# A first expert unit in two dead buffers, earlier gelu reads and a new chunk order in a hybrid mixer and MoE layer

## The edit

Four things change.

- `PLAN`: the four chunks of `GT2` come behind those of `GL` and `GA` instead of ahead of them.
- The first unit of expert 0 is loaded into `z_lru` and `z_k`, mixer buffers that are free by then, behind six other expert units and ahead of the loads that wait for `WO`. The ring holds the units from the second one on, so that all unit numbers move by one unit. `b_e1`, `h_rows` and the junk outputs of the squares of y move to other buffers; the row of `GT2` is stored ahead of those squares and is spread after the first four experts.
- The first four experts are straight code on every engine, and the loop runs seven times. In the straight part each expert load waits for its own slot, where before all waited for the last vector chunk first.
- ScalarE reads gelu chunks 6 and 7 ahead of `exps(1)`, `gate_powers(1)` and `prob_t(1)`.

```diff
@@ -57,7 +57,7 @@
 N_ADA_A = KT
 G1, SH2, SC2, GT2 = range(4)
 PLAN = ("LX0 LX1 LX2 LX3 G10 G11 QC0 G12 QC1 G13 SH20 QC2 SH21 SH22 QC3 SH23 KC SC20 VC SC21 GATES0 SC22 SC23 "
-        "LY0 LY1 LY2 GATES1 LY3 GT20 GT21 GT22 GT23 GL0 GL1 GL2 GL3 GA0 GA1 GA2 GA3 WO0 WO1 WO2 WO3").split()
+        "LY0 LY1 LY2 GATES1 LY3 GL0 GL1 GL2 GL3 GA0 GA1 GA2 GA3 GT20 GT21 GT22 GT23 WO0 WO1 WO2 WO3").split()
 
 
 def chunks(name, count=4):
@@ -78,6 +78,8 @@
 
 
 MIXER_USED = used(MIXER_CHUNKS - 1)
+AHEAD = 2
+FIRST, FIRST_USED = MIXER_CHUNKS - AHEAD, MIXER_USED - AHEAD
 E1_CHUNKS, E2_CHUNKS = KT, KT // 2
 EXPERT_CHUNKS = E1_CHUNKS + E2_CHUNKS
 UNROLL = 4
@@ -207,8 +209,9 @@
         ux = v3(z_h, 0, TT, D)
         u_t = v3(z_attn, 0, KT, T)
 
-        b_e1 = z_lru[0:2 * EXPERTS, 1024:2048]
-        h_rows = z_lru[:, 0:512]
+        b_e1 = z_t[0:2 * EXPERTS, 512:1536]
+        h_rows = z_c[:, 1024:1536]
+        ahead = z_lru, z_k
         hsel = v4(z_attn, 0, 4, 2, BLOCK)
         g_c, u_c, s_g = (z_attn[:, 512 * i:512 * (i + 1)] for i in (1, 2, 3))
         act_t = v4(z_q, 0, 4, 2, BLOCK)
@@ -221,7 +224,7 @@
         pick = v3(z_t, 0, TT, BLOCK)
         bias_pick = z_t[0:2 * EXPERTS, 256:256 + BLOCK]
         fin = v3(z_lru, 0, TT, D)
-        junk_y, junk_x1 = (v3(z, 0, 2, 512) for z in (z_t, z_c))
+        junk_y, junk_x1 = (z_t[:, 0:512], z_c[:, 1024:1536]), v3(z_c, 0, 2, 512)
         last_junk = z_c[:, 0:1024]
 
 
...
@@ -282,18 +285,21 @@
 
         def wait_expert_unit(eng, r, m, turn):
 
-            n = MIXER_CHUNKS + r * EXPERT_CHUNKS + m
+            n = FIRST + r * EXPERT_CHUNKS + m
             assert n % 2 == 0
             eng.wait_ge(landed[n % RING], turn * (16 * TURNS) + 16 * loads(n))
 
         def expert_slot(r, m):
-            return (MIXER_CHUNKS + r * EXPERT_CHUNKS + m) % RING
-
-        def all_experts(eng, body, pool=None):
+            return (FIRST + r * EXPERT_CHUNKS + m) % RING
+
+        def all_experts(eng, body, pool=None, between=None):
 
             groups = EXPERTS // UNROLL
-            with eng.Fori(0, groups) as q:
-                body(q, q, None)
+            body(0, 0, None, first=True)
+            if between is not None:
+                between()
+            with eng.Fori(0, groups - 1) as q:
+                body(q + 1, q + 1, None)
             eng.wait_ge(rank_done, 1)
             more = eng.value_load(more_i[0:1, 0:1], min_val=0, max_val=PASSES - 1)
             with eng.If(more > 0):
@@ -378,20 +384,36 @@
             w_e1 = a["w_e1"][0].rearrange("e (j p i) n -> e j p (i n)", i=2, p=P)
             w_e2 = a["w_e2"][0].rearrange("e (j p i) n -> e j p (i n)", i=4, p=P)
 
-            def experts(turn, q, p):
+            def load_ahead():
+
+                sp.wait_ge(merged, KT)
+                sp.wait_ge(sh2_turned, 1)
+                sp.wait_ge(rows_out_2, 16 * 4)
+                for i in range(2):
+                    sp.dma_start(ahead[i][:, :], w_e1[0, 0][:, SLOT * i:SLOT * (i + 1)]).then_inc(ahead_landed, 16)
+
+            def experts(turn, q, p, first=False):
                 for r in range(UNROLL):
                     for m in range(0, EXPERT_CHUNKS, 2):
-                        n = MIXER_CHUNKS + r * EXPERT_CHUNKS + m
-
-                        sp.wait_ge(chunk_used, turn * (UNROLL * EXPERT_CHUNKS) + (n - MIXER_CHUNKS + MIXER_USED - RING + 2))
+                        n = FIRST + r * EXPERT_CHUNKS + m
+                        if first and n < MIXER_CHUNKS:
+                            continue
+                        if first and n == MIXER_CHUNKS + 12:
+                            load_ahead()
+                        if first and n - RING in VECTOR_CHUNKS:
+                            sp.wait_ge(vector_used, VECTOR_CHUNKS.index(n - RING + 1) + 1)
+                        elif first:
+                            sp.wait_ge(chunk_used, used(n - RING + 1) if n - RING < MIXER_CHUNKS else n - MIXER_CHUNKS + MIXER_USED - RING + 2)
+                        else:
+                            sp.wait_ge(chunk_used, turn * (UNROLL * EXPERT_CHUNKS) + (n - MIXER_CHUNKS + MIXER_USED - RING + 2))
                         unit = ring[:, n % RING:n % RING + 2, :].rearrange("p i n -> p (i n)")
+                        e = slice(r, r + 1) if first else bass.ds(q * UNROLL + r, 1)
                         if m < E1_CHUNKS:
-                            src = w_e1[bass.ds(q * UNROLL + r, 1), m // 2].rearrange("e p n -> (e p) n")
+                            src = w_e1[e, m // 2].rearrange("e p n -> (e p) n")
                         else:
-                            src = w_e2[bass.ds(q * UNROLL + r, 1), (m - E1_CHUNKS) // 2].rearrange("e p n -> (e p) n")
+                            src = w_e2[e, (m - E1_CHUNKS) // 2].rearrange("e p n -> (e p) n")
                         sp.dma_start(unit, src).then_inc(landed[n % RING], 16)
 
-            sp.wait_ge(vector_used, len(VECTOR_CHUNKS))
             all_experts(sp, experts)
 
 
...
@@ -760,15 +782,19 @@
                     for k in range(KT):
                         if k == 0:
                             pe.wait_ge(hsel_done, done + 1)
-                        if k % 2 == 0:
+                        early = first and r == 0 and k < AHEAD
+                        if early:
+                            pe.wait_ge(ahead_landed, 16 * 2)
+                        elif k % 2 == 0:
                             wait_expert_unit(pe, r, k, turn)
-                        w = ring[:, expert_slot(r, k), :]
+                        w = ahead[k] if early else ring[:, expert_slot(r, k), :]
                         for b in range(2):
                             for c in range(2):
                                 mm = pe.matmul(ps[64 * c:64 * (c + 1), 4 + b, :], hsel[:, k % 4, k // 4, :],
                                                w[:, b * D + 512 * c:b * D + 512 * (c + 1)], start=False, stop=(k == KT - 1),
                                                tile_position=(0, 64 * c))
-                        mm.then_inc(chunk_used, 1)
+                        if not early:
+                            mm.then_inc(chunk_used, 1)
 
                     gather(done + 2)
                     pe.wait_ge(route_t_done, 1)
@@ -1299,21 +1325,25 @@
                                       ps[0:EXPERTS, 6, 0:T].rearrange("p (t s) -> p t s", t=TT))
             ins.then_inc(route_t_done, 1)
             dve.tensor_tensor(more_i[:, :], passes_f[:, 1:2], passes_f[:, 3:4], ALU.add).then_inc(rank_done, 1)
-            def experts(turn, q, p):
+            def experts(turn, q, p, first=False):
                 for r in range(UNROLL):
                     done = turn * UNROLL + r
                     e = q * UNROLL + r
+
+                    def column(at):
+                        return slice(at, at + 1) if first else bass.ds(at, 1)
+
                     if p is not None and r == 0:
                         dve.wait_ge(rank_done, p + 2)
 
-                    dve.wait_ge(chunk_used, turn * (UNROLL * EXPERT_CHUNKS) + (MIXER_USED + r * EXPERT_CHUNKS + 1))
+                    dve.wait_ge(chunk_used, turn * (UNROLL * EXPERT_CHUNKS) + (FIRST_USED + r * EXPERT_CHUNKS + AHEAD + 1))
                     for t in range(TT):
 
                         dve.tensor_scalar(scat[:, t].rearrange("p a s -> p (a s)"), slot_no[:, :, :].rearrange("p a s -> p (a s)"),
-                                          rank[:, t, bass.ds(e, 1)], route_w[:, t, bass.ds(e, 1)], ALU.is_equal, ALU.mult)
-                    pick_tokens(bass.ds(e + 1, 1))
-
-                    dve.wait_ge(chunk_used, turn * (UNROLL * EXPERT_CHUNKS) + MIXER_USED + r * EXPERT_CHUNKS + E1_CHUNKS)
+                                          rank[:, t, column(e)], route_w[:, t, column(e)], ALU.is_equal, ALU.mult)
+                    pick_tokens(column(e + 1))
+
+                    dve.wait_ge(chunk_used, turn * (UNROLL * EXPERT_CHUNKS) + (FIRST_USED + r * EXPERT_CHUNKS + E1_CHUNKS))
                     dve.tensor_scalar(g_c, ps[:, 4, :], LIMIT, None, ALU.min).then_inc(g_done, 1)
                     dve.tensor_scalar(u_c, ps[:, 5, :], LIMIT, -LIMIT, ALU.min, ALU.max).then_inc(g_done, 1)
                     dve.wait_ge(g_done, done * 3 + 2)
@@ -1325,7 +1355,7 @@
                     dve.wait_ge(act_t_ps, done * 2 + 2)
                     dve.tensor_copy(act_t[:, 0:2].rearrange("p a b c -> p (a b c)"), ps[:, 6, 0:T]).then_inc(act_t_d, 1)
                     hsel_out(done + 2)
-                    dve.wait_ge(chunk_used, turn * (UNROLL * EXPERT_CHUNKS) + MIXER_USED + (r + 1) * EXPERT_CHUNKS)
+                    dve.wait_ge(chunk_used, turn * (UNROLL * EXPERT_CHUNKS) + (FIRST_USED + (r + 1) * EXPERT_CHUNKS))
                     dve.tensor_copy(o_sb, ps[:, 6, :]).then_inc(o_done, 1)
 
             def next_pass(p):
@@ -1528,12 +1558,12 @@
             for n in (4, 5):
                 read_ly(n)
                 gelu_sig(n)
+            read_ly(6)
+            read_ly(7)
             exps(1)
             gate_powers(1)
```

(18 more changed lines are left out.)

## What the kernel has to compute

```python
def reference(x, c, ...):                       # x (1, 256, 1024) float32, c (1, 1024)
    mod = silu(c) @ w_ada + b_ada
    sh1, sc1, gt1, sh2, sc2, gt2 = split(mod, 6)
    h = rms_norm(x, g_pre_mix) * (1 + sc1) + sh1
    # mixer: proj = h @ w_in + b_in -> q, k, v, lx, ly, ga, gl; q and k with rope
    #   attn : 16 query heads, 4 key/value heads, window 128, with sinks
    #   lru  : rg_lru(conv(lx)) * gelu(ly)      (tanh form of gelu)
    #   y    = (sigmoid(ga) * attn + sigmoid(gl) * lru) @ w_out + b_out
    x = x + gt1 * rms_norm(y, g_post_mix)
    h = rms_norm(x, g_pre_ffn) * (1 + sc2) + sh2
    # MoE: top 4 of 32 experts per token
    #   g, u = split(h[rows] @ w_e1[e] + b_e1[e], 2); g = min(g, 7); u = clip(u, -7, 7)
    #   out  = (g * sigmoid(1.702 * g) * (u + 1)) @ w_e2[e] + b_e2[e], weighted and added up
    return x + gt2 * rms_norm(y, g_post_ffn)
```

## Where the time went without the edit

| | before |
|---|---|
| median of 3 runs | 1187.1 us (1186.31 to 1187.59) |
| profiled execution, its own time | 1186.7 us |
| its span in the profile | 1185.0 us |
| granted TensorE clock, mean | 0.997 |
| TensorE busy | 1117.0 us (94%) |
| VectorE, ScalarE, GpSimd busy | 347.1, 180.7, 21.1 us |
| DMA | 462.16 MB, mean 390 GB/s |
| chain that ended last | PE 59%, DMA 33%, DVE 3%, ACT 2% |

### Profiler output for the unedited kernel

One profiled execution on the slowest core, in us unless ns is written; L12 is line 12 of the kernel. 1 busy time (PEld: TensorE's weight loads), 2 busy tenths in 40 slices (PEclk: granted clock), 3 DMA queues, 4 the chain that ended last, 5 costly groups with the idle time before them and its releaser, 6 DMA issues.

```text
span 1185.0 us, 14072 instructions
## 1 busy us (share of the span) xinstructions
PE 1117.0 (94%) x5479; PEld 498.7 (42%) x5479; DVE 347.1 (29%) x805; ACT 180.7 (15%) x398; POOL 21.1 (2%) x35
## 2 busy tenths in 40 slices
PE   6999989999999999999999999999999999999996
PEld 4788878553333333333333333333333333333332
DVE  2497657441122211221111111111111111111113
ACT  3146752220001001000100010001000100010002
POOL 1012000000000000000000000000000000000000
PEclk9999999999999999999999999999999999999999
DMA  9999911969999999999999999999999999999994
GB/s 335 377 377 372 364 41 71 386 251 430 429 427 428 429 427 430 427 428 430 427 430 428 430 427 428 430 427 430 428 429 428 428 430 427 430 428 429 428 427 174
DMA packets 65552, 462.16 MB, mean 390 GB/s; under 512 B 5434, under 2 KB 30450, under 8 KB 40949
## 3 DMA queue, kind: packets, MB, share of 16 engines
q1 hardware_dynamic: 62560, 456.16, 93.0%
q10 hardware_dynamic: 2965, 5.64, 1.5%
HBM read 460.72 MB, written 1.06 MB: 390 GB/s over the span
## 4 chain that ended last, share of the span: by engine, by line
PE 59%; DMA 33%; DVE 3%; ACT 2%; SPq 2%; issue 1%; DVEq 0%; ACTq 0%
DMA ring<-in_w_e 32%; PE ps L768 22%; PE ps L795 13%; PE ps L515 7%; PE ps L738 3%; PE ps L700 3%; PE ps L635 2%; PE ps L757 2%; SPq L317 2%; PE ps L451 1%; DMA ring<-in_w_in 1%; PE ps L731 1%; ACT z_p L1474 1%; PE ps L784 1%; PE ps L780 1%
## 5 line engine op out<-in xcount | busy, mean ns | idle before, releaser
L768 PE MATMUL ps<-ring,z_attn 128*64 128x512 f32 x2048 | 456.0, 596 | 40.9 <-DMA ring<-in_w_e 40.9
L768 PEld LDWEIGHTS ps<-ring,z_attn 128*64 128x64 f32 x2048 | 140.3, 137 | 354.4 <-issue 268.9
L795 PE MATMUL ps<-ring,z_q 128*64 128x512 f32 x1024 | 226.8, 594 | 2.7
L1317 DVE TENSOR_SCALAR z_attn<-ps 128x512 f32<-128x512 f32 x32 | 22.1, 692 | 392.4 <-PE ps L768 392.4
L795 PEld LDWEIGHTS ps<-ring,z_q 128*64 128x64 f32 x1024 | 84.6, 137 | 122.8 <-issue 114.9
L1653 ACT ACTIVATE z_attn<-z_attn 128x512 f32<-128x512 f32 x32 | 20.2, 630 | 758.2 <-DVE z_attn L1317 758.2
L515 PE MATMUL ps<-z_h,ring 128*128 128x256 f32 x544 | 122.1, 384 | 3.9 <-ACT z_t L1494 3.7
L515 PEld LDWEIGHTS ps<-z_h,ring 128*128 128x128 f32 x544 | 103.7, 192 | 19.8 <-ACT z_t L1494 4.0
L1329 DVE COPY z_q<-ps 128x512 f32<-128x512 f32 x32 | 22.1, 691 | 207.4 <-PE ps L795 207.4
L738 PE MATMUL ps<-z_q 64*128 64x512 f32 x264 | 65.6, 615 | 0.8 <-DVE z_q L1329 0.8
L700 PE MATMUL ps<-z_h,z_t 128*64 128x512 f32 x264 | 62.5, 593 | 0.1
(11 more groups left out here) (245 smaller groups left out, 664.8 us busy)
## 6 DMA issues: line engine op xcount, KB each, us to landing
ring<-in_w_e SPq DMA_DIRECT2D x192, 2048.0 KB, 32.9
ring<-in_w_in SPq DMA_DIRECT2D x18, 1024.0 KB, 12.4
ring<-in_w_ada SPq DMA_DIRECT2D x16, 1024.0 KB, 12.5
ring<-in_w_ada SPq DMA_DIRECT2D x16, 512.0 KB, 10.6
ring<-in_w_in SPq DMA_DIRECT2D x8, 512.0 KB, 12.0
ring<-in_w_out SPq DMA_DIRECT2D x4, 1024.0 KB, 12.0
z_attn<-in_x ACTq DMA_DIRECT2D x1, 1024.0 KB, 5.1
z_gate<-in_x ACTq DMA_DIRECT2D x1, 1024.0 KB, 5.0
```

Source lines behind the costliest of these rows:

```text
L768: mm = pe.matmul(ps[64 * c:64 * (c + 1), 4 + b, :], hsel[:, k % 4, k // 4, :], w[:, b * D + 512 * c:b * D + 512 * (c + 1)], start=False, s ...
L795: mm = pe.matmul(ps[64 * c:64 * (c + 1), 6, :], act_t[:, k % 4, k // 4, :], w[:, (k % 2) * D + 512 * c:(k % 2) * D + 512 * (c + 1)], start ...
L1317: dve.tensor_scalar(g_c, ps[:, 4, :], LIMIT, None, ALU.min).then_inc(g_done, 1)
```

## Timing with the edit

The edit hardly moved the run time (-0.23%).

The changed kernel takes 1184.02 us (median of 12 runs, 1183.25 to 1184.85), the kernel before in the same measurement 1186.99 us (12 runs, 1184.48 to 1187.83). The ratio is 0.9977, 95% interval 0.9969 to 0.9985: faster by 3.0 us or 0.23%. The prediction said 1182.5 us, range 1180.0 to 1185.3.

The account below looks back on a forecast made before the run. TensorE bounds the kernel until expert 0, then the weight stream almost to the end. Sum: 1187.1 - 5.2 (reads) - 0.6 (unit landed ahead) + 1.2 (spread) = 1182.5 us, range 1180.0 to 1185.3.

Parts of the forecast that it names:

- every microsecond at the start of expert 0 comes off the end: TensorE up to expert 0 (258.45 us): each microsecond it gets there sooner shortens the whole time by as much.
- the softmax chain moves along with TensorE: Behind the gelu reads: the softmax chain starts from TensorE's scores and should move along with its gain; no separate size.
- the wait does not merely move: Denies the rival: wait moves to L515 at 172.75, 5.2 us given back, 1187.7 us; 0.13 within 0.2%, 0.03 slower.
- the reads gain 5.2 us: L515's wait for the chunk 7 read and the slowed matmuls behind it: moving the reads ahead gains 3.3 + 1.9 us.
- the two reads delay the exps, and so the transposes, by about 0.5 us: ScalarE near 141.16 us: both gelu reads ahead push exps and transposes back by about 0.5 us.
- the low clock costs 1.9 us: 16 matmuls after the 3.73 us wait: 5.41 us at clock 0.86 instead of 3.5, a gain of 1.9 us.
- the unit landed ahead brings only 0.6 us: Expert 0's first unit: takes 4.9 us from the stream, but restart comes 3.5 us later; about 0.6 us left.
- a hole in the stream, sized at 0.8 us: After the restart: three units (14.7 us) bridge 15.5 us to the first `w_e2` unit's use, 0.8 us short.
- the spread of 0.52 MB costs 1.2 us in the full stream: Spread of the last vector, moved from the gap into the saturated weight stream: 1.2 us lost.
- the chunk order touches nothing that binds: Vector chunk order in `PLAN`: touches only loads that were early enough; no term in the sum.
- straight code costs nothing: First four experts as straight code: touches nothing that binds; no term in the sum.

## Review

### Why the prediction was right, and where its terms were off

The main cause of the measured 3.0 us is that ScalarE reads gelu chunks 6 and 7 out of their PSUM bank before, and no longer after, the exps of the second group of heads. Before the change TensorE waited 3.73 us for that bank, and then ran its next 16 matmuls in 5.41 instead of 3.62 us, with the granted clock at 0.50 (1.2 GHz, half of the full 2.4) from about 153.6 to 157.1 us. With this move alone, in the kernel before, the time was 1182.23 us against the 1186.92 us that the kernel before took beside it, 4.7 us less; with everything else of the change and without this move it was 1189.15 us, 2.2 us more than before. The largest part of those 2.2 us is the spread of the last vector (0.52 MB), which now runs in the full weight stream (2.07 us, below).

- That every microsecond at the start of expert 0 comes off the end: right. With the reads alone expert 0 started 4.53 us earlier, the weight stream was ahead by 4.56 us when 182 of the 192 expert units were still to land and by 4.48 when 10 were, and the time fell by 4.7 us.
- That the softmax chain moves along with TensorE, and the wait does not merely move: right. The next wait of TensorE on that chain was 0.17 us before (at 172.75 us) and after (at 168.35).
- That the reads gain 5.2 us (3.3 of waiting, 1.9 of clock): right in kind, 0.5 us too large by the times (4.7 us) and 0.7 us by the start of expert 0 (4.53 us). The step that failed in it is that the two reads delay the exps, and so the transposes, by about 0.5 us. They delayed the exps by 2.0 us (143.18 against 141.16), since the exps' table load of 1.28 us, hidden in idle time before, came behind the reads. TensorE waited 0.80 us ahead of its transposes, and these took 1.92 instead of 1.47 us. With a one-element Exp ahead of the reads, which puts the load back into idle time, that wait was gone, expert 0 started 0.90 us sooner and the time fell from 1182.23 to 1181.03 us. That is 5.9 us below the kernel before, more than the 5.2: the delay by the reads themselves, for which the sum took off 0.5 us, did not reach TensorE. So the term came as close as it did because a cost left out (the load, 1.2 us by the times) was in part made up by one that was not there.
- That the low clock costs 1.9 us: 1.8 us in the one profiled execution. No run took the clock apart from the wait, and the kernel before has executions with less and with more of it: the one of 36 with a mean granted clock of 0.998 took 1184.60 us, the others, at 0.994 to 0.997, 1185.78 to 1189.44 us.
- That the unit landed ahead brings only 0.6 us: it brought nothing that shows. The time was 1184.02 us with it and 1183.92 us without it. The traces bear the mechanism out: a unit fewer to come (4.9 us), a restart one unit use later (3.5 us), and then a hole in the stream, sized at 0.8 us and measured at 1.24 us (the lead over the kernel before fell from 6.06 to 4.82 us).
- That the spread of 0.52 MB costs 1.2 us in the full stream: too small. Put back ahead of expert 0, with the unit in the ring, the time fell by 2.07 us, from 1183.92 to 1181.85. The traces show 1.35 to 1.43 us of it, a second spread cost 1.05 us more, and 0.7 to 1.0 us of the difference is not settled.
- That the chunk order touches nothing that binds: no run changed it by itself. With the chunk order, the straight code and the moved buffers in place, but the unit in the ring and the spread in the gap, the kernel took 1181.85 us, with none of them 1182.23 us, so together they cost nothing that can be measured. That straight code costs nothing: in the traces the stream loses 0.35 to 0.53 us from about 380 to 575 us in the five kernels that have it, and 0.06 us in the one with the reads alone, and the times do not show this.

The sum with the measured terms (reads, unit, spread) is 1187.0 - 4.7 + 0.0 + 2.1 = 1184.4 us; the measured time is 1184.0 us. The prediction was 1.5 us too low, and the three terms were off in the same direction.

### What to carry to other kernels

Where a saturated weight stream sets the end, ask of each part of a change whether it lets the stream restart sooner, or adds to what the stream must carry: here one move of two PSUM reads was worth 4.7 us, while a 2 MB buffer outside the ring won nothing: the stream restarts when a ring slot has been used, and with the first unit elsewhere that comes 3.5 us later. Small transfers belong in the time in which the stream rests; here 0.52 MB in the full stream cost 1 to 2 us. When ScalarE work is moved ahead, look which idle time hid the table loads of what now comes behind it, and load the table there: one added Exp of one element brought 1.2 us.

### What the runs showed of the hardware

- An idle time of 3.7 us of TensorE had a second cost half its size: the clock fell to 0.50, and the next 16 matmuls took 5.41 us against 3.62 us. In that profile the clock fell 1.3 us after TensorE had started again (153.6 against 152.34 us). In a profile of the whole change with the reads put back it fell 0.3 us before (151.4 against 151.68), and the matmuls took 5.25 us.
- A transfer of 0.52 MB landed in 3.6 us while the weight queue rested and in 10.3 us in the full stream at 428 GB/s.
- A table load cost 1.28 us and no more: in the kernel with the early Exp, the preceding instruction ended at 137.55, the load started at 137.56 and the Exp at 138.86.
- Instruction fetch goes over the same DMA engines as the data: 16 packets of 16 KB with the loop over eight groups, 20 with the first group as straight code. They have a queue of their own, with 0.1% of the engines' time.
